# A decoder block on eight cores: transposes of the first stage given to DMA, and the orders of some loads and of the MLP's second pair changed

## What was changed

The rows `xs` are turned by a DMA transpose from SBUF to SBUF into `xT`; `ret` and `swa` are stored as they are and turned by DMA transposes when the second stage loads them. The transposes on TensorE, the copies out of PSUM and their semaphores are gone. In SyncE's program the transpose of rows c+2 now stands ahead of the load of rows c+3. Ahead of the MLP the second pair is loaded before `wdn`, its squares come after ten of the first pair's activations, its roots on GpSimd after 13, and its transposes on TensorE after 20 and 25 of the up-projection's tiles in place of 10 and 16. In the prefix some loads and the first rows' squares and scaling come at other steps.

```diff
@@ pe_first
-        def rows(c):
...
-            pe_transposes(pe, bankh[7 if c == 0 else 6], xs[c % 2], pe_xt)
...
         def qr(c):
-            pe.wait_ge(ac_xT, c + 2)
+            wait_xT(pe, c)
...
             if c >= 1:
-                pe.wait_ge(ve_rT, c)
+                pe.wait_ge(ve_sw, 2 * c - 1)
...
-        def ret_rows(c):
-            pe.wait_ge(ve_ret, 4 * c + 4)
-            pe.wait_ge(ve_sw, 2 * c + 1)
-            pe_transposes(pe, bankh[4], ret[c % 2], pe_rt)
-
-        def swa_rows(c):
...
@@ (the chunk's loop)
             if more:
                 g_lo(c + 1)
-            ret_rows(c)
-            swa_rows(c)
-            if c + 2 < NT:
-                rows(c + 2)
             if more:
                 g_hi(c + 1)
@@ act_squares
         if c >= 1:
-            act.wait_ge(pe_xt, c)
+
+            wait_xT(act, c - 2)
             act.wait_ge(ve_xs, c)
@@ sp
+    def sp_turn(sp, c):
+
+        sp.wait_ge(ve_xs, c + 2)
+        if c >= 2:
+            sp.wait_ge(pe_sv, c - 1)
+        if c >= 3:
+            sp.wait_ge(pe_g, 2 * (c - 3) + 2)
+            sp.wait_ge(st_xT[c % 3], 16 * (c // 3))
+        sp.dma_start_transpose(out=xT[c % 3][:], in_=xs[c % 2][:]).then_inc(ld_xT[c % 3], 16)
+
     def sp_group(sp, g):
...
+        for cc in range(2):
+            sp.dma_start_transpose(out=retTg[g % 2][:, cc, :, :], in_=ret_d[2 * g + cc]).then_inc(ld_brs[g % 2], 16)
+        for cc in range(2):
+            sp.dma_start_transpose(out=swaTg[g % 2][:, cc, :, :], in_=swa_d[2 * g + cc]).then_inc(ld_brs[g % 2], 16)
@@ sp_first, its loop
+            if c + 2 < NT:
+                sp_turn(sp, c + 2)
             if c + 3 < NT:
                 sp_rows(sp, c + 3)
...
-            sp.wait_ge(ve_rT, c + 1)
-            sp.dma_start(out=retT_d[c], in_=retT[c % 2][:].rearrange("p k t -> p (k t)")).then_inc(st_retT[c % 2], 16)
-            sp.wait_ge(ac_swT, c + 1)
-            sp.dma_start(out=swaT_d[c], in_=swaT[c % 2][:].rearrange("p k t -> p (k t)")).then_inc(st_swaT[c % 2], 16)
             if c + 2 < NT:
-                sp.wait_ge(ac_xT, c + 4)
+                wait_xT(sp, c + 2)
                 sp.dma_start(out=xT_d[c + 2], in_=xT[(c + 2) % 3][:].rearrange("p k t -> p (k t)")
                              ).then_inc(st_xT[(c + 2) % 3], 16)
+            sp.wait_ge(ve_ret, 4 * c + 4)
+            sp.dma_start(out=ret_d[c], in_=ret[c % 2][:]).then_inc(st_ret[c % 2], 16)
+            sp.wait_ge(ve_sw, 2 * c + 2)
+            sp.dma_start(out=swa_d[c], in_=swa[c % 2][:]).then_inc(st_swa[c % 2], 16)
@@ sp_second, its end
         sp.wait_ge(pe_ys, 4 * NG)
+        for i in range(2):
+            sp.wait_ge(st_x1[i], 32)
+        sp_pair(sp, 1)
+
         sp.wait_ge(st_wdn, 16 * 8)
         for j in range(7):
             sp.dma_start(out=wdn[:, j * 4:(j + 1) * 4, :], in_=wdn_d[j].rearrange("p (q c) -> p q c", q=4)
                          ).then_inc(ld_wdn[j], 16)
-        for i in range(2):
-            sp.wait_ge(st_x1[i], 32)
-        sp_pair(sp, 1)
@@ pe_third
-            up(g, 0, 10)
+            up(g, 0, 20)
             if g + 1 < NG:
                 pe_prep(pe, 2 * g + 2)
-            up(g, 10, 16)
+            up(g, 20, 25)
             if g + 1 < NG:
                 pe_prep(pe, 2 * g + 3)
-            up(g, 16, 32)
+            up(g, 25, 32)
@@ act_third
-        act_row_squares(act, 1)
         for g in range(NG):
-            up(g)
+            up(g, 0, 10)
+            if g == 0:
+                act_row_squares(act, 1)
+            up(g, 10, 32)
@@ pool_third
-        pool_row_root(pool, 2)
-        pool_row_root(pool, 3)
         for g in range(NG):
             for ft in range(32):
+                if g == 0 and ft == 13:
+                    pool_row_root(pool, 2)
+                    pool_row_root(pool, 3)
@@ prefix
-            if i == 20 or i == 24:
-                act_squares(act, -1 if i == 20 else 0)
+            if i == 26 or i == 27:
+                act_squares(act, i - 27)
...
-            if p == 8:
+            if p == 7:
...
-            if p == 9:
+            if p == 11:
                 weights(ld_kr, KR, KR + 512)
```

More of the change, by code:

```diff
@@ L114, in build @@
     xT_d = nc.dram_tensor("xT_s", [NT, 128, 8 * 128], BF16, kind="Internal").ap()
-    retT_d = nc.dram_tensor("retT_s", [NT, 128, 8 * 128], BF16, kind="Internal").ap()
+    ret_d = nc.dram_tensor("ret_s", [NT, 128, 1024], BF16, kind="Internal").ap()
     wdn_d = nc.dram_tensor("wdn_s", [8, 128, 4096], BF16, kind="Internal").ap()
-    swaT_d = nc.dram_tensor("swaT_s", [NT, 128, 4 * 128], BF16, kind="Internal").ap()
+    swa_d = nc.dram_tensor("swa_s", [NT, 128, 512], BF16, kind="Internal").ap()
     sem = nc.alloc_semaphore
@@ L163, in build @@
     xT = sb.ring(3, [128, 8, 128], BF16, "xT")
-    retT = sb.ring(2, [128, 8, 128], BF16, "retT")
-    swaT = sb.ring(2, [128, 4, 128], BF16, "swaT")
+    ret = sb.ring(2, [128, 1024], BF16, "ret")
+    swa = sb.ring(2, [128, 512], BF16, "swa")
     S = sb([128, 1024], F32, "S")
@@ L183, in build @@
     PTs = sb([128, 2, 8, 128], BF16, "PTs")
-    ret = sb.ring(2, [128, 1024], BF16, "ret")
-    swa = sb.ring(2, [128, 512], BF16, "swa")
     kdec = sb.ring(2, [128, 4, 128], BF16, "kdec")
@@ L253, in build @@
     ld_xin = [sem("ld_xin%d" % i) for i in range(2)]
-    ac_ss, po_ms, po_rs, ve_xs, pe_xt, ac_xT = [sem(n) for n in ("ac_ss", "po_ms", "po_rs", "ve_xs", "pe_xt", "ac_xT")]
+    ac_ss, po_ms, po_rs, ve_xs = [sem(n) for n in ("ac_ss", "po_ms", "po_rs", "ve_xs")]
+    ld_xT = [sem("ld_xT%d" % i) for i in range(3)]
     pe_qr, pe_kr, pe_qs, pe_sv, pe_v, pe_g = [sem("pe_" + n) for n in ("qr", "kr", "qs", "sv", "v", "g")]
@@ L264, in build @@
     pe_kv, ve_S, po_sb = sem("pe_kv"), sem("ve_S"), sem("po_sb")
-    pe_rt, ve_rT, pe_swt, ac_swT = sem("pe_rt"), sem("ve_rT"), sem("pe_swt"), sem("ac_swT")
     st_xT = [sem("st_xT%d" % i) for i in range(3)]
-    st_retT = [sem("st_retT%d" % i) for i in range(2)]
-    st_swaT = [sem("st_swaT%d" % i) for i in range(2)]
+    st_ret = [sem("st_ret%d" % i) for i in range(2)]
+    st_swa = [sem("st_swa%d" % i) for i in range(2)]
     ld_wrs, ld_wg, ld_wo, ld_gb = [sem("ld_" + n) for n in ("wrs", "wg", "wo", "gb")]
@@ L292, in after_first @@
     def after_first(e):
-        e.wait_ge(pe_swt, NT)
-        e.wait_ge(ac_swT, NT)
+        e.wait_ge(pe_kv, 2 * NT)
+        e.wait_ge(ac_tp, NT)
         e.wait_ge(ac_es, NT)
-        e.wait_ge(ve_rT, NT)
+        e.wait_ge(ve_S, 4 * NT)
         e.wait_ge(po_gn, NT)
@@ L303, in after_first_stores, with wait_xT @@
         for i in range(2):
-            e.wait_ge(st_retT[i], 16 * (NT // 2))
-            e.wait_ge(st_swaT[i], 16 * (NT // 2))
+            e.wait_ge(st_ret[i], 16 * (NT // 2))
+            e.wait_ge(st_swa[i], 16 * (NT // 2))
+    def wait_xT(e, c):
+        e.wait_ge(ld_xT[c % 3], 16 * (c // 3 + 1 + (1 if c % 3 == 2 else 0)))
     def pe_prefix(pe):
@@ L434, in dve_prefix @@
                 centre((i - 5) // 3)
-            if i == 28 or i == 30:
-                if i == 28:
+            if i >= 30:
+                if i == 30:
                     dve.wait_ge(ld_c1, 16 * 5)
-                dve_rows(dve, -1 if i == 28 else 0)
+                dve_rows(dve, i - 31)
         for ft in range(8):
@@ L497, in sp_prefix @@
                 sp.wait_ge(ve_wv, k - 1)
-            if k == 4:
+            sp.dma_start(out=wvf[k % 2][:], in_=w_in_d[k * 128:(k + 1) * 128, VR:VR + 1024]).then_inc(ld_wv[k % 2], 16)
+            if k == 6:
                 for t_, d_ in ((c_dt, c_dt_d), (c_kd, c_kd_d), (c_ge, c_ge_d)):
@@ L504, in sp_prefix @@
                 sp_rows(sp, 0)
-            sp.dma_start(out=wvf[k % 2][:], in_=w_in_d[k * 128:(k + 1) * 128, VR:VR + 1024]).then_inc(ld_wv[k % 2], 16)
     def pe_transposes(pe, dst, src, done):
@@ L610, in ret_scores @@
             if c >= 1:
-                pe.wait_ge(ac_swT, c)
+                pe.wait_ge(ve_sw, 2 * c)
             else:
@@ L621, in win_scores @@
             if half == 0:
-                pe.wait_ge(ac_xT, min(c + 3, NT + 1))
                 if c >= 1:
                     pe.wait_ge(ve_S, 4 * c)
+                else:
+                    pe.wait_ge(ve_pn, 8 * NGX)
             else:
@@ L722, in pe_first @@
         g_lo(0)
-        rows(1)
         g_hi(0)
@@ L766, in act_first @@
     def act_first(act):
[L767 to L775, removed]
         def qr(c):
@@ L834, in p_rows @@
             act.copy(out=PTs[:, 1, :, :].rearrange("p n t -> p (n t)"), in_=bankh[5][:, 0:1024]).then_inc(ac_tp, 1)
[L836 to L843, removed]
         act_squares(act, 1)
@@ L940, in gated @@
             if c >= 2:
-                dve.wait_ge(pe_rt, c - 1)
+                dve.wait_ge(st_ret[c % 2], 16 * (c // 2))
             for h in range(4):
@@ L951, in win_norm @@
             if c >= 2:
-                dve.wait_ge(pe_swt, c - 1)
+                dve.wait_ge(st_swa[c % 2], 16 * (c // 2))
                 dve.wait_ge(ve_sw, 2 * (c - 1))
```

(44 more changed lines are left out.)

## What the kernel has to compute

```
h = RMSNorm_pre(x)
q_r, k_r, v_r, g_r, q_s, k_s, v_s, gate_r, gate_s = split(h @ W_in)     # D_MODEL 1024
y_r = (swish(g_r) * GroupNorm(Retention_chunkwise(q_r, k_r, v_r))) @ W_ret_out   # 4 heads, chunk 128
y_s = SWA_GQA_sinks_ALiBi(q_s, k_s, v_s) @ W_swa_out                             # 8 heads, window 128
x  += RMSNorm_post((sigmoid(gate_r) * y_r + sigmoid(gate_s) * y_s) @ W_out)
x  += RMSNorm_post(relu(RMSNorm_pre(x) @ W_up)^2 @ W_down)                       # D_FF 4096
```

## The kernel as it stood

| | before |
|---|---|
| median of 3 runs | 2257.65 us |
| profiled execution, its own time | 2257.95 us |
| its span in the profile | 2256.1 us |
| TensorE (PE) busy in the span | 2169.7 us (96%) |
| TensorE busy, 230 to 900 us | 654.2 of 670 us |
| VectorE (DVE) / ScalarE (ACT) busy, 230 to 900 us | 427.4 / 364.4 us |
| DMA `xin<-x`, 512 KB, median from issue to landing | 4.8 us |
| DMA `retT_s<-retT`, 256 KB, the same | 2.1 us |
| DMA `xT_s<-xT`, 256 KB, the same | 4.0 us |
| scaling of a chunk's rows (L878), records | 30, from 199.6 to 760.2 us |
| two copies of `retT` in successive chunks | start 503.46 and 522.61 us |

### One profiled run, no edit

How to read it: one execution, slowest core, us unless ns; L and a number is a source line. 1 busy time by engine, 2 the same in 40 slices (tenths; PEclk the granted TensorE clock), 3 DMA queues, 4 the chain that set the end, 5 groups by cost and what they waited for, 6 DMA issues and landing times.

```text
span 2256.1 us, 53728 instructions; the slowest of 8 cores (2243.2 to 2256.1 us)
## 1 busy us (share of the span) xinstructions
PE 2169.7 (96%) x18872; PEld 1545.2 (68%) x18872; DVE 871.0 (39%) x1639; ACT 841.2 (37%) x1965; POOL 704.2 (31%) x1168
## 2 busy tenths in 40 slices
PE   6699999999999979999999969999999999999998
PEld 3346777777777757778877756666666666666665
DVE  4575667776677633333333331111111111111110
ACT  4345556666666522222222222333333333333322
POOL 2213111111111112222222234444444444444442
PEclk9899999999999979999999989999999999999999
DMA  9957511111111154566555560111111111111000
GB/s 158 165 105 125 121 65 65 65 59 61 58 62 65 46 146 118 158 164 161 140 143 150 137 249 32 38 39 39 38 38 38 39 38 39 38 38 39 20 20 19
DMA packets 80290, 188.38 MB, mean 83 GB/s; under 512 B 8736, under 2 KB 21152, under 8 KB 79008
## 3 DMA queue, kind: packets, MB, share of 16 engines
q1 hardware_dynamic: 55328, 143.53, 18.3%
q0 software_dynamic: 24128, 40.38, 12.5%
q10 hardware_dynamic: 576, 1.05, 0.2%
HBM read 170.77 MB, written 62.91 MB: 104 GB/s over the span
## 4 chain that ended last, share of the span: by engine, by line
PE 92%; DMA 4%; issue 1%; DVE 1%; POOL 1%; SPq 1%; ACT 0%; DVEq 0%; POOLq 0%; ACTq 0%
PE bank L1438 20%; PE bank L1455 20%; PE bank L1139 17%; PE bank L533 10%; PE bank L527 8%; PE bank L1180 5%; PE bank L337 2%; PE bank L327 2%; PE bank L511 2%; DMA xb<-xprev 2%; PE bank L666 1%; PE bank L634 1%; DMA cx<-out 1%; PE bank L640 1%; PE bank L677 1%
## 5 line engine op out<-in xcount | busy, mean ns | idle before, releaser
L1438 PE MATMUL bank<-cxT,wup 128*128 128x256 bf16 x4096 | 456.2, 273 | 18.5 <-ACT rr L1478 18.5
L1438 PEld LDWEIGHTS bank<-cxT,wup 128*128 128x128 bf16 x4096 | 399.7, 98 | 68.9 <-issue 18.7
L1455 PE MATMUL bank<-wdn,uT 128*128 128x512 bf16 x2048 | 444.6, 379 | 0.0
L1549 POOL TENSOR_TENSOR uT<-rr 128x256 bf16<-128x256 f32 x512 | 350.3, 692 | 95.8 <-ACT rr L1478 91.5
L1455 PEld LDWEIGHTS bank<-wdn,uT 128*128 128x128 bf16 x2048 | 200.4, 98 | 238.2
L1507 DVE SCALAR_TENSOR_TENSOR ctmp<-bank,dss,gpml 128x512 f32<-128x512 f32 x64 | 45.1, 747 | 658.0 <-POOL dss L1539 658.0
L1478 ACT ACTIVATE rr<-bank 128x256 f32<-128x256 f32 x512 | 196.0, 383 | 260.1 <-PE bank L1438 191.3
L533 PE MATMUL bank<-winA,xT 128*128 128x512 bf16 (+1 forms) x1288 | 258.3, 348 | 0.0
L1139 PE MATMUL bank<-xTg,wg 128*128 128x256 bf16 x2048 | 235.9, 274 | 1.8 <-DVE retT L983 1.8
L1139 PEld LDWEIGHTS bank<-xTg,wg 128*128 128x128 bf16 x2048 | 201.4, 98 | 29.4 <-issue 2.0
L527 PE MATMUL bank<-xT,winA 128*128 128x128 bf16 x3336 | 207.6, 219 | 2.0 <-ACT xT L775 1.3
(11 more groups left out here) (124 smaller groups left out, 2509.0 us busy)
## 6 DMA issues: line engine op xcount, KB each, us to landing
xin<-x SPq DMA_DIRECT2D x32, 512.0 KB, 4.8
xres<-x SPq DMA_DIRECT2D x32, 512.0 KB, 5.8
out<-xres SPq DMA_DIRECT2D x32, 512.0 KB, 4.4
cx<-out SPq DMA_DIRECT2D x16, 1024.0 KB, 5.1
out<-cx SPq DMA_DIRECT2D x32, 512.0 KB, 2.6
xb<-xprev POOLq DMA_DIRECT2D x16, 512.0 KB, 11.5
xT_s<-xT SPq DMA_DIRECT2D x32, 256.0 KB, 4.0
retT_s<-retT SPq DMA_DIRECT2D x32, 256.0 KB, 2.1
```

The lines of the kernel that those rows point to most:

```text
L1438: ins = pe.matmul(bank[n % 3][:, 0:256], lhsT=wup[:, k, ft * 128:(ft + 1) * 128], rhs=cxT[g % 2][:, k, :], start=(k == 0), stop=(k == 7))
L1455: ins = pe.matmul(bank[4 + 2 * cc + ct][:], lhsT=uT[:, ff, cc * 128:(cc + 1) * 128], rhs=wdn[:, ff, ct * 512:(ct + 1) * 512], start=(ff == ...
L1549: pool.tensor_tensor(out=uT[:, ft, :], in0=rr[n % 2][:], in1=rr[n % 2][:], op=ALU.mult).then_inc(po_u, 1)
```

## Measured

Run time went down by 1.2%.

The kernel after takes 2229.54 us (median of 5 runs) against 2257.65 us: ratio 0.9875, 95% interval 0.9847 to 0.9903, some 28 us faster. Some executions of either kernel are a tenth or more longer, with a lower granted clock on the cores of one die; the ratio and its interval are taken without them.

What follows compares the result with a forecast made beforehand. The prediction took TensorE to bound the first stage, with a new loop of about 17.2 us per chunk after the change. Sum: 2257.65 - 31 (chunks) - 16 (MLP's start) = about 2211 us, range 2175 to 2335.

Steps and rivals of the forecast that it cites:

- About 1.0 us per chunk, 31 us in all: First stage: chunks close in about 17.2 us against 18.4 now, taken as about 1.0 us each, 31 us in all.
- a new loop: First stage: scaling, DMA transpose, row load, squares, gate, next scaling close in about 17.2 us, against 16.8 for TensorE alone.
- 16 of the 18.5 us at the MLP's start: MLP's start: TensorE's single 18.5 us wait for an activation, 16 us taken as gained by loading the second pair first.
- The prefix counted as nothing: Before chunk 0: the prefix was given no gain or loss in the sum.
- The strongest way to the other side: First stage: DMA transpose holds SyncE's queue 6 us; chunk about 22 us, kernel near 2357 us; slower by over 1%: 0.30.

## Review

### Why the prediction was right, and where its terms were not

The main cause of the gain is what the forecast named: in the first stage TensorE sets the time, and 20 transposes of 128x128 per chunk left it. Chunks 2 to 30 fell from 555.5 to 522.8 us. That is shown and not only argued: with the twenty transposes put back on TensorE, and nothing else, those chunks took 554.7 us and the kernel 34 us more than the kernel after (ratio 1.0024 in place of 0.9875). The copies out of PSUM, which left ScalarE and VectorE as well, are worth at most the 0.8 us between 555.5 and 554.7.

The time forecast, 2211 us, was 18.5 us too low, well inside its range. Term by term:

*About 1.0 us per chunk, 31 us in all.* Measured 32.7 us over 29 chunks. The size was right by luck, because two errors cancelled. The forecast put a chunk of before at 18.4 us, which is what 32 chunks give from about 210 to 800 us, and the transposes at 1.6 us by the busy times of their groups: 16.8 us for TensorE alone. But the stage ran from 189 to 804 us, two copies of `retT` in successive chunks start 19.15 us apart, and by the starts in the timeline the transposes cost 1.12 us: TensorE alone needs 18.03 us. Against its 16.8 us the forecast set a new loop (scaling, DMA transpose, load of the next rows, squares, gate) of 17.2 us, which was to bind, so it gave 1.0 us in place of 1.6. The length of that loop was about right: the rows were to be there 5.9 us after the scaling (512.6 to 518.5) and were read 5.9 us after it (502.91 to 508.77), and the loop closes with 0.67 us of room in 18.03 us, in about 17.4 us. It does not bind, because TensorE takes longer than the forecast had it; TensorE waits for nothing in steady chunks. A group's busy time is not what its removal frees when matmuls overlap; the distance between starts is.

*16 of the 18.5 us at the MLP's start.* This is the step that failed most. Measured 10.3 us there, less 5.8 us lost over the rest of the MLP: 4.5 us net. A second wait stood right behind the one that was to go. VectorE scaled the second pair only after the second stage's last two stores had landed, and these lay behind the 8 MB of down weights in SyncE's queue; VectorE waited 20.6 us for them. With only three of the eight loads ahead of the stores the start took 32.6 us, not 40.2. The trace of before shows this wait already. The matmul that ended the 18.5 us started at 1344.88 us, and the scaling waited for the same stores until 3.8 us later:

```profile
1348.68 2.84 DVE L1245 SCALAR_TENSOR_TENSOR cxs<-cx,css,gpl 128x1024 bf16<-128x1024 f32 x2 [19.27 <-DMA out<-xres]
```

In the other pairs TensorE now waits a little, 3.4 us in all; with the MLP's orders of before these waits were gone and the rest took 883.8 us again, not 889.5.

*The prefix counted as nothing.* The prefix became 13.8 us shorter, and chunks 0 and 1 took 24.6 us more: 10.8 us net against the kernel. The prefix's gain is partly its order of loads (chunk 0 began at 175.3 us with the new order and at 183.2 with the old one). The loss is contention: early DMA transposes and row loads are issued while 7 MB of weights for the second stage are under way. A transpose landed in 18.7 us where the median is 3.1, and TensorE, which had turned those rows itself, waited 13.7 us for it; a row load landed in 20.4 us where the median is 4.2, and TensorE waited 12.8 us for ScalarE, which stood before the squares of those rows. In the 40 us from 190 on, which hold the end of the first wait and the second, the granted clock was 0.77 in the mean: it was 0.50 (1.2 GHz) by the end of each wait, and for 4.8 us after each TensorE worked at that level. With the weights spread over later chunks it stayed at 1.00 in these 40 us, both waits were gone, and the kernel took 2196.35 us (ratio 0.9747).

*The second stage*, which the forecast left out of its sum, became 3.6 us shorter.

The Trainium skill ("DMA: Bandwidth & Descriptors", section "Issuing engines are not separate DMA queues") says that DMAs started by SyncE, ScalarE or GpSimd run on the same 16 DMA engines and interleave. This trace agrees: GpSimd's loads held up SyncE's transposes, from 3.1 to 18.7 us.

*The strongest way to the other side*, a transpose that holds SyncE's queue for 6 us, did not come: it took 1.23 us to issue, and the row load behind it landed in 4.2 us in the median, where before it was 4.8. (The price given for it had a slip: a chunk of 22 us is 3.6 us above the forecast's own 18.4, not 3.8.)

The Trainium skill ("VectorE: DVE Perf Modes", section "The three transpose paths") gives 390 ns for a 128x128 transpose on TensorE and 1309 ns by DMA. By the first figure alone, twenty per chunk would have been an estimated 7.8 us; here back-to-back transposes start 56 ns apart, each 219 to 222 ns long, and eight blocks land by one DMA in 3.1 us. The measurement decides.

### What to carry to other kernels

Work taken off the engine that bounds a stage is worth the distance between instruction starts, not the sum of overlapped busy times. Work that moves to DMA is paid where the queues are already full: look at what else is under way when its first instances are issued, and move the loads that nobody needs yet. Before a long wait is counted as gained, look in the same trace for the next one behind it, on every engine that feeds the same instruction.

### What the runs showed of the hardware

A DMA transpose of 128x1024 bf16 from SBUF to SBUF landed in 3.1 us in the median, near the plain 256 KB stores (2.1 to 4.0 us before), although the packets under 512 B rose from 8736 to 93760. From HBM the same size took 6.3 us (5.3 us in the run with the second stage's weights spread over chunks 3 to 16) against 4.5 us for a plain load of already turned rows; the second stage, which asks one group ahead, did not get longer by it (508.5 us after, 512.1 before).
